# Head norms of the second mixer: each square in two rounded parts, summed two weight chunks later

### Which function is being tuned?

```python
def rms_norm(x, g):
    y = x * lax.rsqrt(jnp.mean(x * x, axis=-1, keepdims=True) + EPS)
    return y * g
...
k = u[..., :D_MODEL].reshape(bsz, L, FOX_HEADS, FOX_HDIM)     # 272 tokens
k = rms_norm(k, g_k)
...
u = rms_norm(h, g_norm) @ w_in
q = rms_norm(u[..., :D_MODEL].reshape(bsz, L, FOX_HEADS, FOX_HDIM), g_q)   # 256 tokens
z = u[..., D_MODEL:]
```

### What does the change do?

A head's square is still made by ScalarE in f32, now in one buffer. ScalarE then copies it rounded to fp32r (`b_SH`), VectorE subtracts that from the square (`b_SL`), and TensorE sums both parts by ones in two fp32r passes into the same PSUM bank. The halves have two buffers each. The next square waits until VectorE has read the one before it, and a square waits for the sum two before it. Sum n stands behind chunk n+2 (before: behind chunk n+1 for the first 16, behind n+2 for the queries). The Ln of a sum comes four steps behind its square throughout.

```diff
-                    b_SQ = [sb(early, f"b_SQ{s}", [P, T]) for s in range(4)]
+                    b_SQ = sb(early, "b_SQ", [P, T])
+                    b_SL = [sb(early, f"b_SL{s}", [P, T], F32R) for s in range(2)]
+                    b_SH = [sb(early, f"b_SH{s}", [P, T], F32R) for s in range(2)]
+                    b_one = sb(early, "b_one", [P, 16], F32R)
...
-                if n >= 4:
-                    act.wait_ge(S("b_sum"), n - 3)
-                act.activation(b_SQ[n % 4][:, 0:w], x[:, h, :], ACT.Square).then_inc(S("b_sq"), 1)
+                if n >= 1:
+                    act.wait_ge(S("b_sq_lo"), n)
+                if n >= 2:
+                    act.wait_ge(S("b_sum"), n - 1)
+                own(act.activation(b_SQ[:, 0:w], x[:, h, :], ACT.Square), "b_sq", n + 1)
+                act.activation(b_SH[n % 2][:, 0:w], b_SQ[:, 0:w], ACT.Copy).then_inc(S("b_sq_hi"), 1)
...
             for k in range(2 * HEADS):
-                if k < HEADS:
+                if k < 2 * HEADS - 2:
                     b_square(k)
-                elif k > HEADS and k < 2 * HEADS - 1:
-                    b_square(k - 1)
...
-                if 3 <= k < HEADS + 3:
-                    b_log(k - 3)
-                elif k > HEADS + 3:
+                if k >= 4:
                     b_log(k - 4)
                 prep(q.c0 + k + 4)
...
+            def b_square_rest(n):
+
+                w = b_squared(n)[2]
+                dve.wait_ge(S("b_sq_hi"), n + 1)
+                if n >= 2:
+                    dve.wait_ge(S("b_sum"), n - 1)
+                dve.tensor_tensor(b_SL[n % 2][:, 0:w], b_SQ[:, 0:w], b_SH[n % 2][:, 0:w].bitcast(F32), ALU.subtract)\
+                    .then_inc(S("b_sq_lo"), 1)
...
+            dve.tensor_copy(b_one[:, :], ones[:, 0:1].to_broadcast([P, 16])).then_inc(S("b_one"), 1)
             for k in range(2 * HEADS):
                 if k % 4 == 0 and k:
                     b_pair(BQ, k // 4 - 1, 0, "b_q")
+                if k < 2 * HEADS - 2:
+                    b_square_rest(k)
...
             b_pair(BQ, HEADS // 2 - 1, 0, "b_q")
+            for n in (2 * HEADS - 2, 2 * HEADS - 1):
+                b_square_rest(n)
...
-                pe.wait_ge(S("b_sq"), n + 1)
+                if n == 0:
+                    pe.wait_ge(S("b_one"), 1)
+                pe.wait_ge(S("b_sq_hi"), n + 1)
+                pe.wait_ge(S("b_sq_lo"), n + 1)
                 if n >= 4:
                     pe.wait_ge(S("b_log"), n - (3 if n < 2 * HEADS - 2 else 1))
-                pe.matmul(PS[:, b_bank[n], 0:w], ones, b_SQ[n % 4][:, 0:w], start=True, stop=True)\
+                one_r = b_one[:, 0:1].to_broadcast([P, P])
+                pe.matmul(PS[:, b_bank[n], 0:w], one_r, b_SH[n % 2][:, 0:w], start=True, stop=False)
+                pe.matmul(PS[:, b_bank[n], 0:w], one_r, b_SL[n % 2][:, 0:w], start=False, stop=True)\
                     .then_inc(S("b_sum"), 1)
...
             for k in range(2 * HEADS):
                 columns(q, k, *b_query_bank(k), pieces=q.x_ready if k < 2 else None)
-                if 1 <= k <= HEADS:
-                    b_sum(k - 1)
-                elif k > HEADS + 1:
+                if k >= 2:
                     b_sum(k - 2)
```

### What did one profiled run look like?

How to read it: one execution, slowest core, us unless ns; L and a number is a source line. 1 busy time by engine, 2 the same in 40 slices (tenths; PEclk the granted TensorE clock), 3 DMA queues, 4 the chain that set the end, 5 groups by cost and what they waited for, 6 DMA issues and landing times.

```text
span 2628.1 us, 51069 instructions
## 1 busy us (share of the span) xinstructions
PE 2587.5 (98%) x20274; PEld 2483.5 (95%) x20274; DVE 1577.4 (60%) x1970; ACT 1209.2 (46%) x1427; POOL 41.2 (2%) x48
## 2 busy tenths in 40 slices
PE   8999999999999999999999999999999999999998
PEld 8999999999999998999999997689999999998887
DVE  6445777665455566677755556886655555554443
ACT  5444456543357665443445444224544444443343
POOL 0000021000000000000000000000000000000000
PEclk9999999999999999999999999999999999999999
DMA  6554532455554434555564653235565656556554
GB/s 226 178 176 160 176 105 81 153 182 177 177 174 161 138 112 136 186 192 192 192 205 164 209 192 126 74 103 189 182 200 189 196 186 199 188 196 205 191 185 152
DMA packets 122306, 446.97 MB, mean 170 GB/s; under 512 B 13610, under 2 KB 13893, under 8 KB 121920
## 3 DMA queue, kind: packets, MB, share of 16 engines
q1 hardware_dynamic: 120672, 438.82, 50.0%
q0 software_dynamic: 1504, 6.32, 0.8%
HBM read 442.99 MB, written 2.10 MB: 169 GB/s over the span
## 4 chain that ended last, share of the span: by engine, by line
PE 91%; DVE 5%; ACT 3%; issue 2%; DMA 0%; POOL 0%; DVEq 0%; SPq 0%; ACTq 0%
PE PS L1928 22%; PE PS L1930 22%; PE PS L1929 22%; PE PS L2036 3%; PE PS L2038 3%; PE PS L2037 3%; PE PS L1991 2%; PE PS L1993 2%; PE PS L1992 2%; PE PS L2361 1%; DVE lo L1082 1%; ACT hi L542 1%; PE PS L2436 1%; PE PS L2313 1%; PE PS L2094 0%
## 5 line engine op out<-in xcount | busy, mean ns | idle before, releaser
L1928 PE MATMUL PS<-XH,hi 128*128 128x256 f32 (+1 forms) x5152 | 1450.9, 282 | 16.0 <-DVE lo L1076 11.3
L1930 PE MATMUL PS<-XH,lo 128*128 128x256 f32 (+1 forms) x5152 | 1447.0, 281 | 0.0
L1929 PE MATMUL PS<-XL,hi 128*128 128x256 f32 (+1 forms) x5152 | 1442.4, 280 | 0.0
L1076 DVE TENSOR_TENSOR lo<-raw,hi 128x1024 fp32r<-128x1024 f32 x704 | 853.1, 1224 | 762.3 <-ACT hi L537 758.6
L537 ACT ACTIVATE hi<-raw 128x1024 fp32r<-128x1024 f32 x704 | 740.4, 1059 | 948.5 <-PE PS L1930 796.6
L1928 PEld LDWEIGHTS PS<-XH,hi 128*128 128x128 f32 x5152 | 971.4, 189 | 20.6 <-issue 16.7
L1929 PEld LDWEIGHTS PS<-XL,hi 128*128 128x128 f32 x5152 | 973.1, 189 | 1.4 <-issue 1.2
L1930 PEld LDWEIGHTS PS<-XH,lo 128*128 128x128 f32 x5152 | 970.4, 188 | 0.0
L1991 PE MATMUL PS<-XH,hi 128*128 128x256 f32 (+1 forms) x768 | 229.4, 299 | 0.3 <-DVE XL L1147 0.3
L1993 PE MATMUL PS<-XH,lo 128*128 128x256 f32 (+1 forms) x768 | 216.2, 281 | 0.0
L1992 PE MATMUL PS<-XL,hi 128*128 128x256 f32 (+1 forms) x768 | 216.0, 281 | 0.0
(11 more groups left out here) (338 smaller groups left out, 1559.2 us busy)
## 6 DMA issues: line engine op xcount, KB each, us to landing
raw<-stream SPq DMA_DIRECT2D x828, 512.0 KB, 3.9
H<-h_in SPq DMA_DIRECT2D x4, 544.0 KB, 7.8
y_win<-windows POOLq DMA_DIRECT2D x2, 1024.0 KB, 7.0
out<-f_y SPq DMA_DIRECT2D x4, 512.0 KB, 3.1
w_t<-w POOLq DMA_DIRECT2D x2, 512.0 KB, 5.5
dftm<-dft POOLq DMA_DIRECT2D x1, 1024.0 KB, 8.3
f_gain<-gain_f POOLq DMA_DIRECT2D x1, 1024.0 KB, 7.8
ml_m<-mask_ml POOLq DMA_DIRECT2D x1, 512.0 KB, 3.9
```

Source lines behind the costliest of these rows:

```text
L1076: dve.tensor_tensor(halves(lo, s, q.tokens), raw_halves(s), halves(hi, s, q.tokens).bitcast(F32), ALU.subtract)\
L1928: pe.matmul(PS[:, bank, 0:n], w_hi, x_hi, start=start, stop=False)
L1929: pe.matmul(PS[:, bank, 0:n], w_hi, x_lo, start=False, stop=False)
L1930: return pe.matmul(PS[:, bank, 0:n], w_lo, x_hi, start=False, stop=stop)
```

### How fast was the old version?

| | before |
|---|---|
| time, median of 3 runs | 2629.84 us (2629.28 to 2631.65) |
| the profiled execution: time, span | 2629.86 us, 2628.1 us |
| TensorE busy over the span | 2587.5 us (98%) |
| VectorE, ScalarE busy over the span | 1577.4 us (60%), 1209.2 us (46%) |
| granted TensorE clock, mean | 0.997 |
| stretch of the 32 query chunks, about | 768 to 882 us |
| TensorE busy from 790 to 820 us, 820 to 850 us | 30.00 us, 28.89 us |
| ScalarE busy from 790 to 820 us, 820 to 850 us | 21.73 us, 23.71 us |
| VectorE busy from 790 to 820 us, 820 to 850 us | 17.59 us, 18.77 us |

### What was predicted before the run?

The prediction took TensorE to bound the stretch: 7.5 us less from cheaper sums, met by 6 to 10 us of new waits, gave no change, 2630.5 us, range 2623.5 to 2636.0 us.

### What happened to the run time?

About level: a run takes 0.28% more time than it did.

| | before | after |
|---|---|---|
| time, median of 14 runs each | 2629.03 us | 2635.70 us |
| lowest to highest | 2625.26 to 2631.65 us | 2634.80 to 2638.55 us |
| ratio, 95% interval | | 1.0028 (1.0021 to 1.0035) |
| profiled execution: time, span | 2629.86 us, 2628.1 us | 2636.45 us, 2634.7 us |
| ScalarE, VectorE busy over the span | 1209.2 us, 1577.4 us | 1223.5 us, 1587.9 us |

The change made the kernel slower by 0.28%. The time lies in the range of the prediction, near its upper end, but the forecast was no change.

A forecast was written before the change was run, and what follows sets the result against it.

The forecast's parts named there:

- the price of a wait: TensorE's new waits around the sines and last squares: counted as 6 to 10 us, with no term for the clock.
- All of it on the path: TensorE's 32 sums: two rounded passes each give back 7 to 8 us, which shortens the kernel in full.
- The gain: Each sum on TensorE: 0.48 us falls to about 0.23 to 0.25 us, 7 to 8 us over 32 sums.
- The new waits: TensorE: 6 to 8 us around two sines and the Exp between, 1 to 4 us at the last two squares.
- slower case: ScalarE's and VectorE's delays add up at both sines, both later Exp batches and tail: some 14 us, 2636.5 us; chance 0.18.
- Each hold grows: ScalarE's holds at the sines: longer, as VectorE makes the new rest ahead of the sine's argument; no size per hold.
- ScalarE works off less per step: ScalarE's plain steps: what it can catch up per step falls from about 1.5 to 0.75 us.

### Why was the prediction wrong?

The main cause of the 6.7 us by which the kernel became slower (2629.03 to 2635.70 us): TensorE waits for its sums longer than before, and the low clock behind the long waits is paid on top. The new work on ScalarE and VectorE comes between TensorE and its sums in a stretch where ScalarE, held for VectorE's sine argument, sets the pace around each sine. TensorE's waits for sums grow by 10.0 us (from 4.95 to 14.95 us between a last column pass and its sum), the low clock behind the two longest waits costs 4.0 us, and the cheaper sums give back 5.6 us: 8.4 us more in the stretch, of which 1.7 us came back elsewhere in the two profiled executions.

The forecast's sum was 7.5 us less for the sums and some 8 us more for the waits, so about 0.5 us more, no change. Of the 7.9 us between that and the 8.4 us measured, the low clock is 4.0 us, the waits 2.0 us and the smaller gain 1.9 us.

- **The step that failed by most: the price of a wait had no clock in it.** The forecast counted a wait at its length and put what follows it at nothing, without a reason. Behind the waits of 4.27 and 3.26 us the granted clock fell to 0.5. With the two waits filled by idle matmuls the first sum started at the same time, the clock stayed at 1.00, and the stretch was 3.6 us shorter (2632.4 us in all). That term alone is the larger part of the distance between the forecast of 2630.5 us and 2635.7 us.
- **"All of it on the path" failed too.** The forecast gave back 7 to 8 us in full. With the two rounded passes put alone into the old schedule (the rest of each square left out) the sums cost 6.4 us less, but the stretch ended only 2.2 us earlier and the kernel took 2627.3 us against 2628.3 us, ratio 0.9996. TensorE reached the second sine earlier, waited there 2.53 us where it had waited 1.28 us, and lost clock behind it. Up to that point the f32 sums had filled time in which ScalarE was not ready: the sum behind the second sine started at 823.09 us where it had started at 823.23 us.
- **The gain was mis-sized as well.** It was 5.6 us for 32 sums. The forecast took two rounded passes at 0.23 to 0.25 us; within and around the sums they took 9.15 us in all, 0.29 us each.
- **The new waits were right in place and too small in the sum.** Less the 0.115 us that a sum takes without a wait, they are 11.4 us in all, where 1.4 us had been. The forecast had 6 to 8 us around the two sines and the Exp between them, measured 5.9 us, and 1 to 4 us at the last two squares, measured 3.3 us. The other 2.2 us, most of them behind the last Exp, stood only in its slower case. Its sum also used 6 to 10 us where its two parts add up to 7 to 12 us.
- **"Each hold grows" was wrong.** ScalarE's hold at the second sine, from its square to the next Ln, took 6.81 us against 7.12 us. What changed is that it began 3.35 us later, for the most part because ScalarE had five copies of 0.46 us more to do since the first sine. That ScalarE works off less per step, as the forecast also said, is what the trace shows. Without the copy, but with VectorE's subtraction and all ties kept, the kernel took 2631.0 us and the waits fell by 4.15 us.
- **A wait behind a sine is one hold, in which ScalarE stands idle for VectorE.** Moving the second sine two steps later hardly changed the time (2635.0 us, a wait of 3.56 us). Making the sines' arguments earlier on VectorE, with no work taken away, gave 2631.2 us. The last two sums done in the old way gave 2633.5 us. The two savings, 4.5 and 2.2 us, are together as large as the whole loss; that they add up was not tried in one kernel.

That the measured time lies inside the range, and close to the forecast's slower case of 2636.5 us, is luck. That case had some 14 us of waits and a full gain; the run had 11.4 us of waits, a smaller gain, and a low clock that no case counted.

### What carries over to other kernels?

In this case a faster matmul on a busy TensorE was worth its saving only up to the next point where another engine is due; follow the other engines' lists to that point, and ask there who would be waited for. Work added to an engine with slack on average is paid where that slack was already spent, here between two holds of ScalarE. Price a long wait of TensorE with its length and with the low clock that may follow it, and look first at what makes an idle engine wait inside a hold: moving that earlier adds no work. Here it brought one new wait of 1.15 us, and the kernel was still 4.5 us faster.

### What was not expected of the hardware?

Part of an f32 sum's cost shows only behind it: the step from the first to the second column pass behind it takes 0.30 to 0.33 us where a pass takes 0.11 us, and behind two rounded passes it takes 0.12 us, but for one sum that ran at the low clock. Counted with that step, an f32 sum costs 0.46 us, as much as four passes of 0.115 us.

Where ScalarE goes from squares to a sine, and from a sine to Ln, the trace shows one table load of 1.28 us and little more: in the run with earlier arguments the load starts at 795.71 us and the sine at 797.01 us. The Trainium skill, "ScalarE: Activation LUTs", section "What ACT_TABLE_LOAD costs", adds a drain of about 1.38 us to the load's 1.28 us; here the measured 1.30 us decides.

The clock fell to 0.5 behind a wait of 2.5 us (the cheaper sums alone) and stayed up behind waits of 1.3 us (before) and 1.8 us (the last two sums in the old way).

Low-clock stretches also differ between the profiled executions in parts of the kernel that no edit touched: behind this stretch there are from one (with the waits filled) to four of them (with the cheaper sums alone, and with earlier arguments), of 3.4 us each apart from the kernel's very end. At half the clock each is worth an estimated 1.7 us. With one profiled execution per kernel, it is open whether an edit brings them or chance does.
